# Prompt attention: the two weights of a wide tile's first half by one exponential of two columns

## What was changed

The reduction of line 1757 is followed on VectorE by a subtraction, joint maximum less the first half's, for both components, into two new columns of `stats` (`N_LESS`). It waits for that reduction. ScalarE then makes both weights with one exponential of the two columns, and waits for the subtraction. The counters `run_done` (now two for each wide tile) and `weight_done` (now one) are adapted.

```diff
--- before.py
+++ after.py
@@ -1193,7 +1193,7 @@
         identb = nc.alloc_sbuf_tensor_at("ident_mask", [P, P], BF16, offset=at[0])
         causalb = nc.alloc_sbuf_tensor_at("causal_mask", [P, P], BF16, offset=at[0] + 2 * P)
         at[0] += 4 * P
-        stats = place("stats", [P, GH * QT, 20], F32, at)
+        stats = place("stats", [P, GH * QT, 22], F32, at)
         p1 = [place("p1_0", [P, 5 * P], F32, p1_at), place("p1_1", [P, 6 * P], F32, wide_at),
               place("p1_2", [P, NP_TOK], F32, [raw_at[0]]), place("p1_3", [P, NP_TOK], F32, [raw_at[1]])]
         p0_at = [p1_at, wide_at, at, at, at, at, at, slot(46)]
@@ -1482,7 +1482,7 @@
         NEW_VALUES, NEXT_Q = 10, 1
         PRE = max(SUMS) - UNITS + 1
         TAIL = PRE
-        N_NM, N_RUN, N_E, N_SA, N_ES, N_SB, N_S, N_LAM, N_T0, N_R1, N_U = 0, 4, 6, 7, 10, 11, 14, 15, 16, 17, 19
+        N_NM, N_RUN, N_E, N_SA, N_ES, N_SB, N_S, N_LAM, N_T0, N_R1, N_U, N_LESS = 0, 4, 6, 7, 10, 11, 14, 15, 16, 17, 19, 20
         S_STEP = 4
 
 
@@ -1664,7 +1664,7 @@
                     if n == 0:
                         act.wait_ge(mx_done, 2 * NU * g + 2 * unit_of(x, n) + c + 1)
                     else:
-                        act.wait_ge(run_done, 4 * GH * g + wides(x) + 1)
+                        act.wait_ge(run_done, 8 * GH * g + 2 * wides(x) + 1)
                     if n == 0 and c == 0 and x >= QT:
                         act.wait_ge(tg_done, NU * g + tgroups(x - QT)[-1][0] + 1)
                     if n == 0 and c == 1 and x >= 4:
@@ -1676,9 +1676,8 @@
                                    bias=stat(x, peak), accum_out=stat(x, total)).then_inc(exp_done, 1)
 
                 def weight(g, x):
-                    for c in range(2):
-                        act.activation(stat(x, N_E + 2 * c), stat(x, N_NM + 2 * c), ACT.Exp, scale=-1.0,
-                                       bias=stat(x, N_RUN + c)).then_inc(weight_done, 1)
+                    act.wait_ge(run_done, 8 * GH * g + 2 * wides(x) + 2)
+                    act.activation(stat(x, N_E, 2, 2), stat(x, N_LESS, 2), ACT.Exp).then_inc(weight_done, 1)
 
                 def hi(g, y):
                     x, n = tile_of(y)
@@ -1755,13 +1754,16 @@
                     if n == 1:
                         dve.wait_ge(mx_done, 2 * NU * g + 2 * u + 2)
                         dve.tensor_reduce(stat(x, N_RUN, 2), stat_pairs(x, N_NM), AX.X, ALU.min).then_inc(run_done, 1)
+                        dve.wait_ge(run_done, 8 * GH * g + 2 * wides(x) + 1)
+                        dve.tensor_tensor(stat(x, N_LESS, 2), stat(x, N_RUN, 2), stat(x, N_NM, 2, 2), ALU.subtract
+                                          ).then_inc(run_done, 1)
 
                 def coefficients(g, x):
                     j, i = divmod(x, QT)
                     wide = parts(x) == 2
                     dve.wait_ge(exp_done, 2 * NU * g + 2 * unit_of(x, parts(x) - 1) + 2)
                     if wide:
-                        dve.wait_ge(weight_done, 8 * GH * g + 2 * wides(x) + 2)
+                        dve.wait_ge(weight_done, 4 * GH * g + wides(x) + 1)
                         step_up(dve.tensor_reduce(stat(x, N_ES, 2, 2), stat_pairs(x, N_E), AX.X, ALU.mult))
                         step_done()
                         step_up(dve.tensor_reduce(stat(x, N_S, 2, S_STEP), stat_pairs(x, N_ES), AX.X, ALU.add))
```

## The program it belongs to

```python
def diff_attend(q, k, v, q_pos, k_pos, lam):
    s = jnp.einsum('ntkgch,nskch->nkgcts', q, k, preferred_element_type=jnp.float32) * SCALE
    mask = k_pos[None, :] <= q_pos[:, None]
    s = jnp.where(mask, s, -jnp.inf)
    p = jax.nn.softmax(s, axis=-1)
    a = p[:, :, :, 0] - lam * p[:, :, :, 1]
    return jnp.einsum('nkgts,nskv->ntkgv', a, v.astype(jnp.float32))
```

## Where the time went without the edit

| what | value |
|---|---|
| median of 3 runs | 2321.88 us (2317.91 to 2322.73) |
| the profiled execution | 2322.94 us, its span 2321.1 us |
| busy in the whole span | PE 90%, PEld 82%, DVE 50%, ACT 44%, POOL 58% |
| busy in 50 us of the stage, 1550 to 1600 us | PE 41.73, PEld 30.06, DVE 34.70, ACT 39.03, POOL 40.65 us |
| exponentials of the scores, line 1675 | 384, 220.7 us busy, 585 ns each |
| maxima, line 1753 | 384, 195.5 us busy, 550 ns each |

### Its profile

One profiled execution on the slowest core, in us unless ns is written; L12 is line 12 of the kernel. 1 busy time (PEld: TensorE's weight loads), 2 busy tenths in 40 slices (PEclk: granted clock), 3 DMA queues, 4 the chain that ended last, 5 costly groups with the idle time before them and its releaser, 6 DMA issues. The chain is left out here.

```text
span 2321.1 us, 38206 instructions
## 1 busy us (share of the span) xinstructions
PE 2083.6 (90%) x12947; PEld 1897.4 (82%) x12947; DVE 1168.8 (50%) x2161; ACT 1024.3 (44%) x1961; POOL 1337.1 (58%) x810
## 2 busy tenths in 40 slices
PE   5999999999718998999999997888888887998998
PEld 5999999999717998999999994666566666667998
DVE  4698888989878003122200006667776753346001
ACT  5555555555546112111221117768777762223111
POOL 3799999999963323444411227778787861225233
PEclk8999999999958998999999997889998988998999
DMA  7112211122124322333433331000010017862221
GB/s 256 47 56 64 64 60 49 54 64 64 46 64 149 93 64 112 85 106 106 118 103 101 101 119 55 20 29 19 18 37 19 1 38 234 255 211 64 65 82 75
DMA packets 183334, 195.31 MB, mean 84 GB/s; under 512 B 12074, under 2 KB 147699, under 8 KB 182611
## 3 DMA queue, kind: packets, MB, share of 16 engines
q1 hardware_dynamic: 183232, 194.12, 27.0%
HBM read 145.46 MB, written 47.63 MB: 83 GB/s over the span
## 5 line engine op out<-in xcount | busy, mean ns | idle before, releaser
L220 POOL TENSOR_TENSOR w_lo<-w_raw,w_hi 128x1024 fp32r<-128x1024 f32 x116 | 281.0, 2424 | 555.0 <-ACT w_hi L216 555.0
L240 PE MATMUL ps<-Hhi,w_hi 128*128 128x352 f32 x1704 | 553.3, 325 | 12.2 <-POOL w_lo L220 12.2
L240 PE MATMUL ps<-Hhi,w_lo 128*128 128x352 f32 x1704 | 547.4, 321 | 0.0
L240 PE MATMUL ps<-Hlo,w_hi 128*128 128x352 f32 x1704 | 547.2, 321 | 0.0
L784 DVE SCALAR_TENSOR_TENSOR ps<-U,dww,ps 128x512 f32<-128x512 f32 x608 | 403.0, 746 | 0.0
L216 ACT ACTIVATE w_hi<-w_raw 128x1024 fp32r<-128x1024 f32 x116 | 122.2, 1054 | 610.3 <-PE ps L240 361.2
L698 POOL TENSOR_TENSOR pool_acc<-pool_acc,prod 128x1024 f32<-128x1024 f32 x144 | 346.1, 2404 | 31.0 <-ACT prod L645 22.7
L240 PEld LDWEIGHTS ps<-Hhi,w_hi 128*128 128x128 f32 x1704 | 320.2, 188 | 18.9 <-POOL w_lo L220 18.8
L240 PEld LDWEIGHTS ps<-Hlo,w_hi 128*128 128x128 f32 x1704 | 320.9, 188 | 0.0
L240 PEld LDWEIGHTS ps<-Hhi,w_lo 128*128 128x128 f32 x1704 | 320.3, 188 | 0.0
L645 ACT ACTIVATE prod<-U,dww 128x1024 f32<-128x1024 f32 x176 | 197.0, 1147 | 249.6 <-POOL pool_acc L698 143.2
(11 more groups left out here) (248 smaller groups left out, 3856.6 us busy)
## 6 DMA issues: line engine op xcount, KB each, us to landing
w_raw<-conv_w_in SPq DMA_DIRECT2D x48, 512.0 KB, 3.9
w_raw<-attn_w_in SPq DMA_DIRECT2D x40, 512.0 KB, 5.1
kpage<-cache_k SPq DMA_DIRECT2D x64, 256.0 KB, 3.0
vpage<-cache_v SPq DMA_DIRECT2D x64, 256.0 KB
res<-Y SPq DMA_DIRECT2D x2, 4224.0 KB, 16.9
gate<-sg SPq DMA_DIRECT2D x16, 528.0 KB, 4.0
sgl<-gate SPq DMA_DIRECT2D x16, 528.0 KB, 4.6
xres<-res SPq DMA_DIRECT2D x16, 528.0 KB, 4.2
```

The lines of the kernel that those rows point to most:

```text
L220: pool.tensor_tensor(wlo[s][:, :, :], raw[s][:, :, :], whi[s][:, :, :].bitcast(F32), ALU.subtract).then_inc(w_lo, 1)
L240: mm = pe.matmul(ps[:, 3 * dst + c, 0:CH], w[:, k, :], r(k)[:, c * CH:(c + 1) * CH], start=start and k == 0 and w is whi[s] and r is rhs_h ...
```

## Expected

The prediction took no engine alone to set the pace, but small handovers between engines in prompt attention. A 5.8 us gain less 2 us given back made some 4 us off 2321.88, so 2318 us, range 2311 to 2325 us.

## Timing with the edit

Run time stayed within half a per cent, up by 0.33%.

Over 20 runs of each, the changed kernel took 2327.38 us and the kernel before 2318.74 us; the ratio is 1.0033, with an interval of 1.0022 to 1.0044. The change makes the kernel slower by a third of a per cent.

A forecast was written before the change was run, and what follows sets the result against it.

The forecast's parts named there:

- ScalarE saves 0.18 us a tile, 11.5 us in all: Prompt attention, 64 wide tiles: removing one of two overlapping weight exponentials saves ScalarE about 0.18 us each, 11.5 us in all.
- About half of that, 5.8 us, is on the path, and 2 us of it are given back: About half of 64 exponential pairs bind, gaining 5.8 us; 2 us return through transposes waiting for a later `aTlo`.
- 50 of the 192 score units: Prompt attention: ScalarE's exponentials wait 56.1 us for VectorE's maxima in these units, where ScalarE's gain is swallowed.
- VectorE takes on 0.18 us a tile, 11.5 us in all: Prompt attention: the added subtraction, dependent on the reduction before it, costs VectorE about 11.5 us, from starts 0.18 us apart.
- The strongest way to the other side: All 55 TensorE waits for `aTlo` grow 0.18 us: 9.9 us more, about 2332 us; slower by over 0.2%: chance 0.13.

## Afterwards

### Why the prediction was wrong

The forecast was a kernel about 4 us faster; it became 8.6 us slower. The main cause of the loss is TensorE's granted clock, which the prediction left out. In prompt attention the clock falls from 2.4 to 1.2 GHz where a head begins, after TensorE has waited several times for other engines. Cut by heads, the stage has 15 stretches; one of the same work takes 31.0 us with a fall and 27.9 us without. In the profile before, three of the 15 had none; in the profile after, none was spared, which is 9.39 us of the 9.64 us that the 15 stretches grew by. The test is the run in which TensorE got useless matmuls (fillers) in its waits at each head's end: the kernel before went from about 2319 to 2301.89 us, the changed one took 2300.80 us, and of the difference of 8.6 us none was seen (-1.3 us, with an interval of -5.5 to +2.9 us). Why the change meets more falls is open; what the runs say of it stands at the end of this section.

Point by point:

- *ScalarE saves 0.18 us a tile, 11.5 us in all.* It saves more: the pair took 0.47 us, the one exponential of two columns takes 0.20 us, which is 17 us over 64 tiles; ScalarE's busy time fell by 14.7 us.
- *About half of that, 5.8 us, is on the path, and 2 us of it are given back.* This step failed. With the one exponential alone and nothing added on VectorE the kernel took 2319.11 us, a ratio of 0.9994 (0.9981 to 1.0007), which is 4.4 us less to 1.6 us more: the 5.8 us were not there. ScalarE waited 65.2 us for VectorE's maxima in place of 56.1 us, so much of the gain came back as waiting, and the 15 stretches took 472.90 us against 472.85 us. That ScalarE went from the pair to the next exponential without a wait was true at the one place where it was read, but one place does not show that the head ends sooner. The share of a half was a guess, and it leaned on "50 of the 192 score units": the row counts exponentials, of which there are 384, and only between 1450 and 1880 us; and 38 more waits there, 33.2 us, are for the joint maximum and were left out.
- *VectorE takes on 0.18 us a tile, 11.5 us in all.* It took on 27.2 us. The forecast priced the subtraction like the small reductions around it, at 0.18 us from start to start; it took 160 to 1203 ns, and the 38 that took over 0.2 us all ended with the GpSimd instruction that ran when they began (1574.78 us for both, in one example). The Trainium skill, page "SBUF — State Buffer", section "Who interferes with whom", states that a VectorE instruction with two SBUF inputs contends with a GpSimd instruction that reads SBUF, and that a reduction on trn2 never contends. The trace agrees: the same difference made by a reduction of pairs took 156 to 161 ns each time.
- *The size of this term is not what the loss is made of, though.* With a reduction put in on VectorE, which never waits for GpSimd, and the two exponentials as before, the kernel took 2330.54 us, a ratio of 1.0040 (1.0025 to 1.0056); with the subtraction put in the same way, waits included, 2327.94 us, 1.0029 (1.0014 to 1.0044). So in these two kernels an operation there brings the loss, whether it waits for GpSimd or not; but its own time on the path does not show: the one stretch that each ran without a fall at its start took 27.87 and 27.89 us, as it did before (27.88 us). And with the fillers the changed kernel's VectorE had the same extra work, and no loss was seen.
- *The strongest way to the other side: every wait of TensorE for `aTlo` grows by 0.18 us, 9.9 us in all.* The size was near the loss by luck, and the mechanism was not it. Those waits grew by 5.7 us in the profile (32.2 to 37.9 us), yet the twelve stretches that have a fall in both profiles grew by only 0.25 us together. And in the kernel before with its stage begun 1.71 us later, those waits were 32.0 us, no more than before, and the time rose by 7.8 us all the same.

What decides whether a given head is spared is not settled. TensorE's timeline at the start of the sixth stretch, which took 27.88 us before and 31.00 us after; before (no fall follows):

```profile
1587.04 0.44 PE L1592 MATMUL ps<-small,p 128*128 128x128 f32 x2 [0.27 <-DVE aTlo L1786]
1588.29 0.38 PE L1576 MATMUL ps<-khi,qhi 64*128 64x256 f32 x2 [0.81 <-ACT p L1675]
...
1588.93 0.47 PE L1610 MATMUL ps<-aThi,vhi 128*128 128x512 f32 x1
1589.25 0.39 PE L1610 MATMUL ps<-aTlo,vhi 128*128 128x512 f32 x1
```

And after (the clock falls):

```profile
1585.64 0.44 PE L1592 MATMUL ps<-small,p 128*128 128x128 f32 x2 [0.58 <-DVE aTlo L1788]
1586.57 0.39 PE L1576 MATMUL ps<-khi,qhi 64*128 64x256 f32 x2 [0.49 <-ACT p L1675]
...
1587.22 0.71 PE L1610 MATMUL ps<-aThi,vhi 128*128 128x512 f32 x1
1587.73 0.63 PE L1610 MATMUL ps<-aTlo,vhi 128*128 128x512 f32 x1
```

TensorE waited 0.27 + 0.81 = 1.08 us and 0.58 + 0.49 = 1.07 us in these rows, then ran the same matmuls, at 0.39 us in one and 0.63 us in the other. The Trainium skill, page "TensorE: Matmul & The Clock Gate", section "What's actually happening", has the clock follow how busy TensorE has been recently. The fillers agree with that; these rows show that the length of the idle time just before does not decide it alone. When the heads come has a part: the kernel before with its stage begun 1.71 us later, and nothing in the heads changed, lost the three spared stretches and took 7.8 us more (4.9 to 10.7 us), as much as the change. So the change need not lengthen any wait that matters: moving the heads in time can be enough. Only one delay was tried, and whether the subtraction does more than move the heads was not separated. Nor is it explained why the reduction alone loses 0.40% and the whole change with the difference made by that reduction 0.09% (interval to 0.24%).

The runs bear the clock out as well. Of 35 runs of the kernel before, the three fastest (2311.80 to 2312.39 us) had mean granted clocks of 0.935 to 0.937, the four slowest (2324.60 to 2327.89 us) 0.927 to 0.930. The mean over these 35 runs is 0.931, over the 20 runs of the changed kernel 0.928.

### What to carry to other kernels

Where the page's clock row is below full speed in a stage, cut the stage into its repeats and compare each one's length and granted clock before pricing instructions: a few tenths of a microsecond on an engine mattered here only through a state worth 3.1 us a head. A small change measured in such a stage can say more about that state than about its own cost; try it with the clock held up too, and try a bare shift in time as a control. And price a VectorE operation by its operands: small work on two SBUF tensors beside a busy GpSimd is not the 0.16 us of a reduction.

### What the runs showed of the hardware

- Useless work made the kernel faster: 23 matmuls of 128x256 at each head's end, about 345 in the 15 stretches, raised the stage's mean granted clock from 0.89 to 0.94 and took 0.7% off the time of the kernel before (2301.89 us).
- A subtraction of two columns was held for 2.03 us beside one GpSimd addition, and ended with it. This was seen with the subtraction moved to the end of its step, which took the kernel to 2355.43 us from the 2327.38 us of the change; there ScalarE's exponential waited for it as well, 17.2 us in all.
- An exponential of two columns without a bias column took a median of 200 ns, less than one of a single column with a bias column, 289 ns.
- A delay of 1.71 us ahead of the stage made the kernel 7.8 us slower: the three stretches that had no fall of the clock before each got one.
